# Loop order at the joins and a phase-rotated scan in a two-layer hybrid decoder trunk

### What is the reference?

```python
def sublayer(x, fn, mod_k, g_pre, g_post, res_weight):
    h = rmsnorm(x, g_pre) * (1.0 + scale) + shift
    return x + res_weight * gate * rmsnorm(fn(h), g_post)
# units: swiglu, mixer A||B, swiglu | swiglu, s5_mixer, swiglu
def swiglu(h, w_in, w_out):                       # 1024 -> 2*2816 -> 1024
    a, b = jnp.split(h @ w_in, 2, axis=-1)
    return (silu(a) * b) @ w_out
def s5_mixer(u, ...):                             # 64 groups of 16 channels, 64 complex states each
    lam_bar = exp(lam * dt)
    bu = einsum('gpn,bsgn->bsgp', b_bar, ug)
    states = associative_scan(x_t = lam_bar * x_{t-1} + bu_t)
    y = einsum('gnp,bsgp->bsgn', cmat, states).real + d_skip * u
    a, b = jnp.split(gelu(y) @ w_glu, 2, axis=-1)
    return a * sigmoid(b)
```

### Which lines change?

Three things are changed, and the static interleaving (`PLAN`), the ring order of the weights and the DMA order with them. First, at joins the first tiles have the input tile k as the outermost loop and go over four banks at once (`about_first`, `av_block`, `win_pair`), so that four banks of matmuls are issued for each input tile. Second, `glu(0)` goes by blocks of tokens: all eight output tiles of block 0 come before those of block 1 (`GATED`), three of its weight tiles are loaded ahead into the gated buffer, and the residual add and the squares of the next norm go by blocks too. Third, the scan no longer is a tree: with cosine and sine tables of the phase of each step, the drive is turned, scanned by VectorE's first-order scan with the real magnitude alone, and turned back. VectorE reads the drive in PSUM and writes the bf16 states itself, half a block at a time; ScalarE's copies and roundings are gone. The tables are calculated on VectorE during the third unit (`turns`), stored to memory and loaded for each half block.

```diff
@@ TensorE: gated unit of part 0, and one of the joins
-                yield from glu(0)
+                yield from glu_blocks()
                 yield from ssm_in(1)
-                for i, (m, nn) in enumerate(JOINED):
-                    yield from win_tile(5, 0, m, nn, i % 2 * 2)
-                yield from win(5, 0, 4)
+                for nn in range(2):
+                    yield from win_pair(5, 0, (0, 2), nn)
+                    for i, m in enumerate((4, 6)):
+                        yield from win_tile(5, 0, m, nn, i * 2)
+                yield from win(5, 0, ms=JOINED_LATER)
...
+GATED = [(0, j) for j in range(8)] + [(1, j) for j in (1, 2, 3, 4, 5, 6, 7, 0)]
+            def av_block(nn):
+                for k in range(8):
+                    mixer_weights(1, "v", k // 4)
+                    w.wait_ge(*h_done(1, 1, nn, k))
+                    for bank in range(4):
+                        if k == 0:
+                            w.wait_ge(*empty[bank])
+                        o = e.matmul(PS(bank), h_at(1, 1, k, (nn * 4 + bank) * 128, 128), own_w(1, "v", k // 4, k % 4 * 512, 512), start=(k == 0), stop=(k == 7))
+                        if k == 7:
+                            o.then_inc(*mixed[1](("av", 1, nn * 4 + bank)))
+                    yield
...
+            def glu_blocks():
+                for j in range(2):
+                    w.wait_ge(ring[SLOT["glu", 0, j]], ("glu", 0, j))
+                for k in range(8):
+                    w.wait_ge(l_g[k], ("g", 0, k))
+                    for j in range(2):
+                        for which in range(2):
+                            bank = j * 2 + which
+                            if k == 0:
+                                w.wait_ge(*empty[bank])
+                            o = e.matmul(PS(bank), rb(("glu", 0, j), k * 256 + which * 128), hbuf(4, 0).b(k * 2048, [[1, 512]]), start=(k == 0), stop=(k == 7))
...
+                for i, (nn, j) in list(enumerate(GATED))[2:]:
...
@@ VectorE: the scan of half a block
-                for lev in range(7):
-                    d = 1 << lev
-                    yield from level(lev, 2 * d - 1, d - 1, 128 // (2 * d))
-                for lev in range(5, -1, -1):
-                    d = 1 << lev
-                    yield from level(lev, 3 * d - 1, 2 * d - 1, (128 - d) // (2 * d))
+                for bank in range(2):
...
+                    tt(both(o_tmp, bank * 2, 2), PS(4 + bank, 128, [[256, 2], [-128, 2], [1, 128]]), sin(bank * 2, 2), ALU.mult)
+                    tt(both(o_b, bank * 2, 2), PS(4 + bank, 0, [[256, 2], [128, 2], [1, 128]]), cos(bank * 2, 2), ALU.mult, ("xc", p, blk, q, bank))
+                tt(part(o_b, 0, 0, 128), part(o_b, 0, 0, 128), part(o_tmp, 0, 0, 128), ALU.add)
+                tt(part(o_b, 1, 0, 128), part(o_b, 1, 0, 128), part(o_tmp, 1, 0, 128), ALU.subtract)
...
+                for pr in range(4):
+                    for im in range(2):
+                        z = X.f(o_b + pr * 1024 + im * 512, [[1, 128]])
+                        e.tensor_tensor_scan(out=z, data0=X.f(o_At + (96 + pairs + pr) * 4, [[0, 128]]), data1=z, initial=0.0, op0=ALU.mult, op1=ALU.add).then_inc(*vs(None))
+                tt(both(o_tmp, 0, 4), X.f(o_b + 512, [[256, 4], [-128, 2], [1, 128]]), sin(0, 4), ALU.mult)
+                tt(both(o_b, 0, 4), both(o_b, 0, 4), cos(0, 4), ALU.mult, ("rt", p, half))
...
+                for im, op in ((0, ALU.subtract), (1, ALU.add)):
+                    tt(X.b(o_xb + q * 2048 + im * 256 + 2, [[256, 4], [1, 127]]), part(o_b, im, 0, 127), part(o_tmp, im, 0, 127), op, ("xb", p, blk, q))
@@ VectorE: tables (turns), 16 times
+                    tt(o(0), a(0), b(0), ALU.mult)
+                    tt(t(0), a(1), b(1), ALU.mult)
+                    tt(o(1), a(0), b(1), ALU.mult)
+                    tt(t(1), a(1), b(0), ALU.mult)
+                    tt(o(0), o(0), t(0), ALU.subtract)
+                    tt(o(1), o(1), t(1), ALU.add, ("R", qt))
@@ ScalarE: gone
-                        e.activation(out=X.f(blk % 2 * 8192 + (pp - 1 + q) * 4, [[8, 2], [16, 128]]), in_=PS(4 + pp // 2 % 2, q * 256, [[128, 2], [1, 128]]), func=AF.Copy).then_inc(*sm_act(("xc", p, blk, pp, q)))
-                        e.activation(out=X.b(o_xb + q * 2048 + im * 256 + 2, [[256, 4], [1, 127]]), in_=X.f(blk % 2 * 8192 + im * 32 + q * 16, [[1, 4], [16, 127]]), func=AF.Copy).then_inc(...)
```

More of the change, by code:

```diff
@@ L99 @@
[L99 to L102, removed]
@@ L118 @@
+e6 n e n e7 n2
 """,
     "dve": """
[L120 to L123, removed]
@@ L182, in consumed @@
         return ("ssmin", key[1], 2 * key[2] + 1, 1)
+    if key[1] == 0 and key[2] % 8 == 0:
+        return ("glu", 0, 0, key[2] // 8, 1)
     return ("glu", key[1], key[2], 1, 1)
@@ L205, in squares_order @@
             out += [(s, p, nn, j) for nn in range(2) for j in range(8)]
+        elif (s, p) == (4, 0):
+            out += [(s, p, nn, j) for nn, j in GATED]
         elif (s, p) == (5, 1):
@@ L305, in program @@
         s_out = [ld("s_out%d" % i) for i in range(2)]
+        l_go = [ld("l_go%d" % i) for i in range(3)]
         l_wl = [ld("l_wl%d" % i) for i in range(16)]
@@ L553, in mixer_tiles, with about_first @@
                         yield from pl(0, g, nn, 2 + nn)
+            def about_first():
+                w.wait_ge(ring[SLOT["about", 0, 0]], ("about", 0, 0))
+                for i, k in enumerate(ABOUT_0):
+                    for nn in range(2):
+                        if k < 4:
+                            w.wait_ge(sm_act, ("yp", 0, k, nn))
+                        else:
+                            w.wait_ge(vs, ("ys", 0, k - 4, nn))
+                        for j in range(2):
+                            bank = j * 2 + nn
+                            if i == 0:
+                                w.wait_ge(*((taken[0], ("pa", 0, 3, nn)) if j else empty[bank]))
+                            o = e.matmul(PS(bank), rb(("about", 0, 0), k * 256 + j * 128), yc(0, k, nn * 512), start=(i == 0), stop=(i == 7))
+                            if i == 7:
+                                o.then_inc(*mm(("about", 0, j, nn)))
+                        yield
+                for j in range(2):
+                    for nn in range(2):
+                        empty[j * 2 + nn] = (ev, ("y", 1, 0, nn, j))
             def about(p):
-                for j in range(8):
+                for j in range(0 if p else 2, 8):
                     key = ("about", p, j // 2)
@@ L638, in dense @@
                 yield from wout(0, 1)
+                yield from about_first()
                 yield from about(0)
-                for tc in range(8):
-                    yield from av(1, tc, tc % 4)
+                for nn in range(2):
+                    yield from av_block(nn)
                 for g in range(4):
@@ L647, in dense @@
                         yield from pl(1, g, nn, g % 2 * 2 + nn)
-                yield from win(2, 0, 0, 11)
+                for nn in range(2):
+                    yield from win_pair(2, 0, (0, 1), nn)
+                yield from win(2, 0, 2, 11)
                 yield from about(1)
@@ L736, in output_sums @@
                                 yield from post_tile(s, p, nn, j, 4 + nn)
+                    elif (s, p) == (4, 0):
+                        for nn, j in GATED:
+                            yield from post_tile(s, p, nn, j, 4 + nn)
                     else:
@@ new lines, in y_phase @@
+                w.wait_ge(vs, ("xb", p, blk, q))
+                bank = lambda g2: 7 - g2 - 2 * (blk == 3 and q)
+                for g2 in range(2):
+                    if blk == 0 and q == 0:
+                        w.wait_ge(an, ("ln", 4 + p, 0, bank(g2) - 6))
+                    elif blk == 3 and q:
+                        w.wait_ge(vs, ("xc", p, 3, 1, 1))
+                    else:
+                        w.wait_ge(sm_act, ("yo", p, blk, 0, g2) if q else ("yo", p, blk - 1, 1, g2))
+                for i in range(4):
+                    for g2 in range(2):
+                        gl = (q * 4 + i) * 2 + g2
+                        e.matmul(PS(bank(g2), i * 128, [[1, 128]]), hbuf(4, p).b(o_T + gl * 256, [[1, 128]]), u8(blk, gl), start=True, stop=False)
+                    for im in range(2):
+                        for g2 in range(2):
+                            c = (q * 4 + i) * 512 + im * 256
+                            x = e.matmul(PS(bank(g2), i * 128, [[1, 128]]), hbuf(4, p).b(o_C + c, [[1, 128]], g2 * 64, 64), X.b(o_xb + c, [[1, 128]], g2 * 64, 64), start=False, stop=(im == 1))
+                            if im and i == 3:
+                                x.then_inc(*small_mm(("yp", p, blk, q, g2)))
+                    if i % 2:
+                        yield
@@ L857, in small @@
                 for p in range(2):
-                    yield from s_phase(p, 0)
-                    for blk in range(4):
-                        if blk < 3:
-                            yield from s_phase(p, blk + 1)
```

(134 more changed lines are left out.)

374 lines of the change are left out of this document (211 added, 163 removed).

### Where does the old version spend its time?

How to read it: one execution, slowest core, us unless ns; L and a number is a source line. 1 busy time by engine, 2 the same in 40 slices (tenths; PEclk the granted TensorE clock), 3 DMA queues, 4 the chain that set the end, 5 groups by cost and what they waited for, 6 DMA issues and landing times.

```text
span 2415.3 us, 34152 instructions; the slowest of 8 cores (2401.0 to 2415.3 us)
## 1 busy us (share of the span) xinstructions
PE 2303.5 (95%) x11353; PEld 1054.1 (44%) x11353; DVE 1287.0 (53%) x2380; ACT 1028.4 (43%) x1579; POOL 339.5 (14%) x468
## 2 busy tenths in 40 slices
PE   3999999999989999999999999989898999999997
PEld 1455444444334444444444444444343444444446
DVE  4687273337766452733283337288456785185215
ACT  4345153243882751631172127343386463354111
POOL 0000311022000004001300130002100001330112
PEclk9999999999999999999999999999898999999999
DMA  9867768755444556565756668846557566449532
GB/s 246 180 132 166 156 131 171 147 118 120 140 70 80 130 126 128 131 137 123 138 126 134 130 132 193 178 98 129 106 130 183 110 142 129 79 75 224 105 60 77
DMA packets 140189, 320.91 MB, mean 133 GB/s; under 512 B 53729, under 2 KB 56161, under 8 KB 140018
## 3 DMA queue, kind: packets, MB, share of 16 engines
q0 software_dynamic: 50400, 161.67, 41.4%
q1 hardware_dynamic: 89618, 157.06, 20.8%
HBM read 445.41 MB, written 36.49 MB: 200 GB/s over the span
## 4 chain that ended last, share of the span: by engine, by line
PE 83%; DVE 5%; ACT 4%; issue 3%; DMA 3%; SPq 2%; POOL 0%; DVEq 0%; ACTq 0%; POOLq 0%
PE ps L443 45%; PE ps L467 20%; PE ps L599 4%; PE ps L487 3%; PE ps L567 2%; DVE xT_sb L1336 1%; PE ps L677 1%; PE ps L583 1%; PE ps L522 1%; PE ps L510 1%; DMA Ureg<-ada_r 1%; SPq L1945 1%; PE ps L534 1%; SPq L1927 1%; DMA ring<-win_r 1%
## 5 line engine op out<-in xcount | busy, mean ns | idle before, releaser
L443 PE MATMUL ps<-HB,ring 128*128 128x512 bf16 x2816 | 635.6, 383 | 14.1 <-ACT HB L1092 10.0
L443 PE MATMUL ps<-HA,ring 128*128 128x512 bf16 x2752 | 609.0, 380 | 6.3 <-DVE Ureg L1261 3.6
L467 PE MATMUL ps<-Ureg,ring 128*128 128x512 bf16 x2464 | 541.8, 379 | 1.5 <-DVE xT_sb L1281 1.4
L1261 DVE TENSOR_TENSOR Ureg<-ps,Ureg 128x512 bf16<-128x512 f32 x352 | 242.3, 689 | 472.0 <-PE ps L443 402.1
L894 ACT ACTIVATE Ureg<-ps 128x512 bf16<-128x512 f32 x352 | 209.5, 596 | 578.5 <-PE ps L443 574.9
L443 PEld LDWEIGHTS ps<-HB,ring 128*128 128x128 bf16 x2816 | 275.7, 99 | 353.4 <-issue 35.5
L443 PEld LDWEIGHTS ps<-HA,ring 128*128 128x128 bf16 x2752 | 267.5, 98 | 329.8 <-issue 12.8
L467 PEld LDWEIGHTS ps<-Ureg,ring 128*128 128x128 bf16 x2464 | 240.0, 98 | 291.6 <-issue 3.5
L1819 POOL DMA_DIRECT2D ring<-win_r x176 | 94.1, 535 | 1151.0 <-PE ps L443 922.9
L916 ACT ACTIVATE Yreg<-ps 128x512 f32<-128x512 f32 x112 | 66.9, 597 | 368.4 <-PE ps L467 368.1
L1274 DVE TENSOR_TENSOR sqt<-ps,Yreg 128x512 bf16<-128x512 f32 x98 | 67.4, 689 | 231.1 <-ACT Yreg L916 227.8
(11 more groups left out here) (214 smaller groups left out, 1931.9 us busy)
## 6 DMA issues: line engine op xcount, KB each, us to landing
ring<-win_r POOLq DMA_DIRECT2D x176, 512.0 KB, 6.2
ring<-ada_r SPq DMA_DIRECT2D x128, 512.0 KB, 4.5
ring<-wout_r POOLq DMA_DIRECT2D x112, 352.0 KB, 5.3
Xs_scr<-xT_sb SPq DMA_DIRECT2D x24, 512.0 KB, 7.6
xT_sb<-Xs_scr SPq DMA_DIRECT2D x24, 512.0 KB, 6.9
xT_sb<-xT SPq DMA_DIRECT2D x16, 512.0 KB, 12.1
ring<-glu_r POOLq DMA_DIRECT2D x16, 512.0 KB, 5.6
xT_sb<-ada_r SPq DMA_DIRECT2D x8, 512.0 KB, 17.2
```

The costliest lines, as they stand in the source:

```text
L443: i = e.matmul(PS(bank), rb(("win", s, p, m), k * 256 + which * 128), h_at(s, p, k, nn * 512), start=(k == 0), stop=(k == 7))
L467: i = e.matmul(PS(bank), rb(key, kk * 128), u_at(m, nn), start=(m == 0), stop=(m == NM - 1))
L1261: e.tensor_tensor(out=u_at(m, nn), in0=PS(bank), in1=u_at(m, nn), op=ALU.mult).then_inc(*gt(("gate", s, p, m, nn)))
```

### How long did it take before?

| | before |
|---|---|
| time, median | 2418.7 us |
| profiled execution | 2416.86 us |
| its span (slowest core) | 2415.3 us |
| TensorE busy | 2303.5 us (95%) |
| VectorE busy | 1287.0 us (53%) |
| ScalarE busy | 1028.4 us (43%) |
| TensorE's share of the chain that ended last | 83% |

### What did the forecast say?

TensorE was taken to bound the kernel, with only its idle time at joins and the half clock behind it to win: about 10, 7 and 8 us, sum 25 us, giving 2394 us, between 2372 and 2414.

### Faster or slower?

The kernel now needs 0.58% less time.

The changed kernel takes 2405.1 us (median) against 2418.1 us for the kernel before: 0.9942 of its time, 95% interval 0.9929 to 0.9955, 13 us less. The forecast was 24.7 us less. Times are medians over all executions, some of which fall in a slower state of the chip; the ratios leave those out, so where a time and its ratio disagree, the ratio counts.

A forecast was written before the change was run, and what follows sets the result against it.

The forecast's parts named there:

- The wait for the scan's output: Window from 1680 us: TensorE's 10.3 us wait for the scan's output mostly goes, about 10 us with its clock.
- The 3.5 us for rounded states: Window from 1680 us, the scan's: TensorE was read as waiting 3.5 us there for the rounded states.
- the tree's 110.0 us: VectorE's tree, one group alone: 110.0 us read as a part's time, against 80 to 90 us estimated for the new scan.
- The joins in the mixer: Windows from 600 and 660 us: input-outermost tiles start on the first h tile, not running out of inputs; about 7 us.
- The gated unit by blocks: Windows from 1800 and 1860 us: block 0's norm runs under block 1's matmuls; about 8 us.
- the tables' calculation on VectorE in the third unit: Third unit: tables cost VectorE perhaps 45 us, where it has room and TensorE is full; nothing on the path.
- The other side: Long VectorE passes of tables and scan hold up PSUM eviction, stalling the dense stream: 2428 us; chance of slower 0.09.

### Why was the prediction right in kind and twice too large?

**What made the kernel faster.** Most of the gain comes from the end of the scan's tree on VectorE. With the kernel before and only its tree cut to one level, nothing else moved, the time was 2402.7 us against 2417.7 (0.994, interval 0.9921 to 0.996); the whole change gives 0.9942 (0.9929 to 0.9955). With all loop orders of the joins put back, the changed kernel took 0.9922 of the time before (0.99 to 0.9944), so these carry none of the gain that the time shows. The tree held VectorE, and VectorE held TensorE in three places: a gate tile that the dense stream waited 3.58 us for on every core, the rounded states (1.1 us in the first scan, 2.4 us in the second, in the median core), and slow clock behind such gaps (granted clock 0.94 from 1550 to 1580 us, 1.00 with the short tree).

**Where the other half went.** The forecast was 25 us. The median core won about 18, chiefly since the gated unit got new waits that the prediction put at nothing; the slowest core won 14, since loads come late on some cores.

**The wait for the scan's output.** The prediction counted 10 us for TensorE's wait for the scan's output (Yd), which goes through memory, and took it that a shorter scan ends it. The size was about right: the wait was 8.3 us in the median core and is zero now. The cause was half right. With the short tree alone the wait stayed at 7.5 us, because the last output matmuls kept their place in TensorE's static order, at about 1710 us, with store and load behind them. In the changed kernel they stand at 1644 us on core 0, and its gated unit begins at 1709 us. That place is open only since the scan is shorter (no run moved it alone): first drive to last output took 155 us before (1555 to 1710 us on core 0) and takes 108 us now (1536 to 1644). Two readings behind this step were off. The 3.5 us for rounded states lie not in the window from 1680 us but at 1598 and 1914 us; they are gone as well. And the tree's 110.0 us are one of three groups and cover both parts: the tree took 102.5 us for a part, and the new scan takes 83.5.

**The joins in the mixer.** The prediction gave 7 us to input-outermost tiles, because TensorE would no longer run out of inputs. That step failed. The stretch fell from 301.9 to 296.9 us, but TensorE's idle time in it stayed (18.9 us before, 18.1 after); the gain is in the clock, 0.966 before and 0.986 after, and with it in the busy time of the same matmuls (283.2 and 278.6 us). Two of the eight cores stayed at 0.966 and 300.9 us. With all joins back the stretch was 301.6 us. With the mixer of part 1 and the starts of (2, 0) and (5, 0) back it was 298.0 us, within what it moves in runs that don't touch it (296.9 to 299.8), so those joins gave nothing that shows. There ScalarE is busy 9.97 of 10 us from 700 to 710 us before and 9.99 after: taking each input as it comes doesn't help where inputs come no sooner. The first join, where inputs come from several engines, gave 2 to 5 us of the stretch. The gated unit's first tiles, input-outermost as well, cost 2 to 4 us: the stretch is 315.5 us with these tiles back too, and 317.5 to 319.7 in the runs that keep them.

**The gated unit by blocks.** The prediction gave 8 us to the norm of block 0 running under the matmuls of block 1. The wait that this is about did end: the first tiles of (5, 0) waited 9.0 us in the median core for ScalarE to write their inputs, before and with the short tree alike, and don't wait for them on any core of the changed kernel. But the new order has waits of its own in that place, 10.3 us more in the median core: its first gated tiles wait 5.8 us for VectorE (0.8 before), the scan's input unit 2.3 us for ScalarE, and tiles of (5, 0) 3.0 us for a bank. TensorE's waits over 0.15 us on the slowest core before (1800 to 1900 us), then after (1720 to 1890 us; L957 belongs to the second scan):

```profile
PE ps L443 <- ACT HB L1092: 8.1, 9, 3.4
```

```profile
PE ps L700 <- DVE Ureg L1405: 4.6, 7, 2.4
PE ps L957 <- DVE xT_sb L1578: 3.6, 1, 3.6
PE ps L662 <- ACT HA L1228: 2.3, 4, 1.3
PE ps L467 <- ACT Ureg L1016: 2.2, 2, 2.0
PE ps L680 <- DVE sqt L1399: 1.1, 1, 1.1
```

So the step was right in its wait and wrong in its gain: it put the new waits at nothing. The stretch as a whole, with the second scan, went from 331.7 to 317.5 us, of which a short tree alone gives 8.0. TensorE's idle time in it fell from 22.2 to 15.4 us, and the busy time of the same matmuls from 308.8 to 302.2 us, with a mean granted clock of 0.953 before and 0.984 after. The block order was not undone by itself, and its share of this stays open.

**What was missed.** The prediction priced the tables' calculation on VectorE in the third unit at 45 us (it took 58.1) and rightly found it off the path: the stretch of the third and fourth unit is 541.2 us in the median core before and after. It didn't price loading them. For each part eight loads of 512 KB join the scan's other loads. On four of eight cores loads of the scan's matrices come late, and the stretch of the first scan is 280.6 to 293.0 us by core, where it was 287.6 to 290.8. The best cores won 7 us there, which the prediction had not counted, the worst lost 2 or more, and the time is that of the slowest core. That these uncounted 7 us stood in for the joins' 7, which failed, is luck. With six of eight table loads cut to a sixteenth no core was over 283.8 us; with an extra copy of 512 KB beside each table load all were over 294 us, up to 315.1, and the time was 1.0023 of the kernel before. The median core won about 18 us, the slowest 14. The tables are not all of it: the load that TensorE waits for took about 4 us before, 15.2 to 16.9 on the late cores, and still 10.8 to 13.8 with most of the table traffic cut. What brings it from 4 to 11 us stays open.

That all DMAs, whichever engine issues them, run on the same 16 DMA engines and interleave is stated by the Trainium skill (DMA: Bandwidth & Descriptors, section "Issuing engines are not separate DMA queues"). The trace agrees with it: the tables go in SyncE's queue and the weights in GpSimd's, and weight loads of 512 KB in the first scan took 6.9 us in the median before, 8.0 us with the tables, 6.9 us with most of the tables cut, and 11.4 us with the extra copies.

**The other side.** The price named for slower was VectorE's long passes holding up PSUM evictions. This happens in the kernel before, in its tree (3.58 us at one gate tile), and the change ends it there; it comes back in a small way in the first gated tiles, which wait 5.8 us for VectorE. What took the rest of the gain back on the slow cores was DMA.

### What carries over to other kernels?

Where the time is the slowest core's, compare the spread of the cores by stage before and after: a change that wins on the median core and adds loads to a stage with little slack pays the price on those cores whose loads come late. A wait on a chain with a static order has two causes, the work's length and the place of its last step: here a shorter scan alone left 7.5 of 8.3 us of the wait, and it ended when the last step also moved. A new order that ends a wait can bring others; price those too. Putting the input outermost gained at most a few us here at the join whose inputs come from several engines, and nothing that shows where one full engine makes them.

### What did the runs show of the hardware that I had not expected?

VectorE's first-order scan took 404 ns (mean) for 128 elements of fp32 per partition, while an elementwise product of 512 took 689 ns and one of 1024 took 1223 ns:

```profile
L1578 DVE TENSOR_TENSOR xT_sb<-xT_sb 128x1024 f32<-128x1024 f32 x32 | 39.1, 1223 | 2.5
L1578 DVE TENSOR_TENSOR xT_sb<-xT_sb 128x512 f32<-128x512 f32 x32 | 20.7, 689 | 1.7
```

By these an element costs (1223 - 689) / 512 = 1.04 ns and an instruction about 689 - 512 x 1.04 = 156 ns (products of 8 elements took 163 to 169 ns). If the scan has the same fixed part, which is an estimate, its element costs (404 - 156) / 128 = 1.9 ns, nearly twice as much. The Trainium skill says that the built-in scan runs at half throughput (DVE: opcode table, instruction layouts, handler registers and perf-mode slots, section "Datapath and trigger behaviour"); the trace agrees.

Eight cores with the same program and no traffic between them differed by 12 us in one stretch, with VectorE's, ScalarE's and GpSimd's work equal to 0.3%; which cores are late changes from one execution to the next. It is not chance which of two neighbours it is: in all 24 pairs of cores (0 and 1, 2 and 3, 4 and 5, 6 and 7) of the six profiled kernels with the new scan, the core that reached the first scan later took longer in it. In the changed kernel the later one came 4 to 10 us behind and took 6 to 12 us longer. In the kernel before and with the short tree this holds in three of eight pairs. What two neighbours share, no run here shows.
